# A two-layer mixer, attention and expert kernel: transposes inside products, another order in the first layer, another queue order and another last combination

### Which function is being tuned?

```python
def conv_branch(...):                    # 512 channels, 31 taps
    u = causal_depthwise_conv(a * sigmoid(gate), conv_w, conv_b)
    return silu(layernorm(u, ln_g, ln_b)) @ w_pw

for i in range(2):
    hn = rmsnorm(h, norm_mix_g[i]); proj = hn @ w_in[i]
    g_a, g_b = split(sigmoid(proj[..., c1:]), 2)
    y_a = conv_branch(proj[..., :c0], ...)
    y_b = ssm_branch(proj[..., c0:c1], ...)   # linear recurrence, gelu, gated product
    h = h + (g_a * y_a + g_b * y_b) @ w_out[i]
    h = h + cross_attention(rmsnorm(h, norm_xattn_g[i]), mem_n, ...)
    hn = rmsnorm(h, norm_ffn_g[i])
    h = h + (swiglu(hn, ...) if i == 0 else moe_swiglu(hn, ...))  # top 2 of 8, softmax weights
return rmsnorm(h, final_norm_g)
```

### Which lines change?

The parts are independent of each other. (1) The transposes of the merged halves: the first two of each layer stand inside the product `ya` 1, the other two inside `out` 0, each after four of the tile products of a chunk. (2) At the start of layer 1 the work of the last quarter of the tables (`x_columns`, `responses`, `t_copies`, `t_close`) is spread around the norm and the gate products. (3) The sync engine no longer waits for the scatter ahead of the expert chunks, only ahead of the second expert's rows. ScalarE and VectorE split four half chunks ahead of an expert, not six. (4) The last expert's result isn't stored: TensorE multiplies it with a weighted selection matrix `gT`, straight into four banks; GpSimd adds the rows of the earlier experts while the last one runs. (5) Layer 0: one channel group of four of the convolution goes to TensorE as 31 products with diagonal matrices that ScalarE makes; the rotation tables (`turns`) are made between the quarters of the tables; injections, gates and splits stand in another order, with scratch space of their own.

```diff
-CONV_DVE = CT_
+CONV_DVE = (CT_ - 1, CT_)
+CONV_PE = CT_ - 1
+CV_PARTS = (0, 16, TAPS)
...
 MIX = ([("us",), ("memT",), ("ct",), ("v", 0), ("gx", 0), ("kt", 0), ("v", 1), ("gx", 1), ("kt", 1), ("k", 0, 0), ("k", 0, 1),
-        ("gx", 2), ("kt", 2), ("k", 1, 0), ("k", 1, 1), ("gx", 3), ("kt", 3), ("gt", 0), ("inj",), ("gt", 1), ("gt", 2), ("y",),
-        ("gt", 3), ("yT",), ("zg", 0), ("za", 0), ("mean",), ("zg", 1), ("var",), ("za", 1), ("rs",), ("ln",),
+        ("gx", 2), ("kt", 2), ("k", 1, 0), ("k", 1, 1), ("gx", 3), ("kt", 3), ("inj", 0), ("gt", 0), ("inj", 1), ("gt", 1),
+        ("cv", 0), ("gt", 2), ("y",), ("cv", 1), ("yT",), ("gt", 3), ("zg", 0), ("za", 0), ("mean",), ("zg", 1), ("var",),
+        ("rs",), ("za", 1), ("ln",),
         ("ya", 0), ("ya", 1)],
-       [("us",), ("v", 0), ("inj",), ("v", 1), ("k", 0, 0), ("k", 0, 1), ("gt", 0), ("y",), ("k", 1, 0), ("k", 1, 1), ("yT",),
+       [("us",), ("v", 0), ("inj", 0), ("inj", 1), ("v", 1), ("k", 0, 0), ("k", 0, 1), ("gt", 0), ("y",), ("k", 1, 0), ("k", 1, 1), ("yT",),
         ("gt", 1), ("mean",), ("gt", 2), ("var",), ("gt", 3), ("rs",), ("zg", 0), ("ln",), ("za", 0), ("zg", 1), ("za", 1),
         ("ya", 0), ("ya", 1)])
 BUILD_X, BUILD_C = (5, 7, 9), (6, 8, 10)
...
         cq = gates[:, 1, 1024:2048].rearrange("p (r j s n) -> p r j s n", r=2, j=JQ, s=LC)
-        ttmp = [tp, arena[:, 8192:10240].rearrange("p (i n) -> p i n", i=4)]
+        flat_conv = conv.rearrange("p c n -> p (c n)")
+        ttmp = [[flat_conv[:, 0:512], flat_conv[:, 512:1024], arena[:, 1024:1536], arena[:, 1536:2048]],
+                [arena[:, 8192 + 512 * i:8704 + 512 * i] for i in range(4)]]
+        scratch = [[hn[:, 1, 0:512], hn[:, 1, 512:1024], gates[:, 0, 1024:1536], gates[:, 0, 1536:2048]],
...
             def expert_rows(it):
 
+                sp.wait_ge(slots_filled, 16 * 2 * TT)
                 sp.wait_ge(ga_done, it * 2 + 2)
                 sp.dma_start(xgt, rows[it + 2]).then_inc(xgt_loaded, 16)
                 sp.wait_ge(ye_ready, it * 4 + 1)
                 sp.dma_start(rows[it], ye).then_inc(ye_stored, 16)
-
-            def last_rows(it):
-
-                sp.wait_ge(ye_ready, it * 4 + 1)
-                sp.wait_ge(ye_stored, it * 16)
-                sp.dma_start(rows[it], ye).then_inc(ye_last, 16)
...
-            sp.wait_ge(slots_filled, 16 * 2 * TT)
             all_experts(0)
...
                         order.sort(key=lambda kt: kt[1])
-                    for k, t in order:
+                    for i, (k, t) in enumerate(order):
                         kk = 4 * c + k
+                        if between is not None and (c, i) == (0, 4):
+                            between()
...
+            def merged_columns(l, i0):
+                need(merged_ready, TT)
+                for i in range(i0, i0 + 2):
+                    o = begin(("mT", l, i))
+                    for j in range(2):
+                        for t in range(TT):
+                            ins = pe.transpose(o[:, j * T + t * P:j * T + (t + 1) * P],
+                                               merged[:, t, (2 * i + j) * P:(2 * i + j + 1) * P], ident[:, :])
+                    end(ins)
...
-                transposes([("hT", l, i) for i in range(4)], hn, hn_ready)
                 if l == 1:
                     x_columns(1, 3)
-                    responses(1, 3)
+                transposes([("hT", l, i) for i in range(4)], hn, hn_ready)
                 for kind in ("cg", "ca"):
                     for i in range(2):
                         channel_major([(kind, l, i)], x_hi, x_lo, fresh=(kind == "cg" and i == 0))
                         if l == 0 and (kind, i) == ("cg", 0):
                             parameters()
+                        if l == 1 and (kind, i) == ("cg", 1):
+                            responses(1, 3)
                 for item in MIX[l]:
                     kind = item[0]
...
+                    elif kind == "cv":
+                        if item[1] == 0:
+                            pe.wait_ge(upad_ready, 1)
+                        pe.wait_ge(diag_ready, CV_PARTS[item[1] + 1])
+                        for k in range(CV_PARTS[item[1]], CV_PARTS[item[1] + 1]):
+                            ins = pe.matmul(ps[:, 7, 0:T], diag[k], upad[:, CONV_PE, k:k + T], start=(k == 0),
+                                            stop=(k == TAPS - 1))
+                        ins.then_inc(cv_done, 1)
...
-                        token_major([("ya", l, n, t) for t in range(TT)], u_hi, u_lo, CT_)
-                transposes([("mT", l, i) for i in range(4)], merged, merged_ready)
+                        token_major([("ya", l, n, t) for t in range(TT)], u_hi, u_lo, CT_,
+                                    between=(lambda: merged_columns(l, 0)) if n == 1 else None)
                 for n in range(2):
-                    token_major([("out", l, n, t) for t in range(TT)], x_hi, x_lo, KD, fresh=x_lo_ready if n == 0 else None)
+                    token_major([("out", l, n, t) for t in range(TT)], x_hi, x_lo, KD, fresh=x_lo_ready if n == 0 else None,
+                                between=(lambda: merged_columns(l, 2)) if n == 0 else None)
 
...
+            last = [bank(len(PLAN) + len(RAT) + k) for k in range(2 * TT)]
+            pe.wait_ge(gated_ready, 1)
+            for t in range(TT):
+                ins = pe.transpose(last[3][:, t * P:(t + 1) * P], pickg[:, t, :], ident[:, :])
+            ins.then_inc(gT_done, 1)
+            pe.wait_ge(gT_ready, 1)
+            pe.wait_ge(ye_final, 1)
+            for t in range(TT):
+                for n in range(2):
+                    pe.matmul(last[2 * t + n], gT[:, t, :], ye[:, n * BLK:(n + 1) * BLK], start=True,
+                              stop=True).then_inc(last_done, 1)
...
+            def diagonals(part):
+                for k in range(CV_PARTS[part], CV_PARTS[part + 1]):
+                    w = taps[:, 0, k * CT_ + CONV_PE:k * CT_ + CONV_PE + 1]
+                    nc.scalar.activation(diag[k], ident[:, :], ACT.Copy, scale=w).then_inc(diag_ready, 1)
...
+                    if l == 0:
+                        dve.wait_ge(cv_done, 2)
+                        link(V.tensor_scalar(conv[:, CONV_PE, :], ps[:, 7, 0:T],
+                                             cols[:, 0, ROW_CB + CONV_PE:ROW_CB + CONV_PE + 1], None, ALU.add))
...
                 if l == 0:
-                    dve.wait_ge(powers_ready, 1)
+                    dve.wait_ge(powers_ready, 2)
+                    turns(V, steps.by, settle, 0, (2, 4, 8))
                     for q in range(4):
                         if q > 0:
                             t_close(0, q - 1)
                         x_powers(0, q)
                         c_powers(0, q)
-                        if q < 3:
+                        if q == 0:
+                            turns(V, steps.by, settle, 0, (16,))
+                        elif q == 1:
+                            turns(V, steps.by, settle, 0, (32,))
+                        elif q == 2:
+                            link(V.memset(hs[:, :, :, 0:1], 0.0))
                             conv_taps(10)
                     low(0, 0)
                     low(0, 1)
                     t_close(0, 3)
-                    dve.wait_ge(powers_ready, 2)
                     decays()
+                    states(0, (1, 0))
+                    low(1, 1)
                     dve.wait_ge(gq_stored, 64)
                     dve.wait_ge(cq_stored, 64)
                     dve.wait_ge(tq_stored, 64)
-                    turns(V, steps.by, settle, 0, (2, 4, 8, 16, 32))
-                    low(1, 0)
-                    states(0, (1, 1))
-                    low(2, 0)
-                    states(1, (2, 1))
-                    low(3, 0)
-                    conv_taps(20)
-                    low(3, 1)
+                    states(1, (2, 0))
+                    low(2, 1)
+                    conv_taps(36)
                     to_tokens(0)
                     to_tokens(1)
-                    conv_taps(20)
-                    split.to(splits_before(TRUNK.bound[("zg", l, 0, 1)]))
+                    low(3, 0)
+                    low(3, 1)
                     for i in range(2):
                         y_low(i)
+                    split.to(splits_before(TRUNK.bound[("zg", l, 0, 1)]))
+                    conv_taps(20)
+                    split.to(splits_before(TRUNK.bound[("zg", l, 1, 1)]))
                     conv_done()
+                    center()
+                    split.to(splits_before(TRUNK.bound[("za", l, 1, 1)]))
                     glu(0)
-                    center()
                     variance()
                     scaled()
-                    swished()
+                    swished(("ya", l, 0, 1))
...
+                depthwise(0, 0)
+                depthwise(0, 1)
+                depthwise(1, 0)
+                merged_low(0)
+                merged_low(1)
+                depthwise(1, 1)
```

(97 more changed lines are left out.)

76 lines of the change are left out of this document (52 added, 24 removed).

### What does the profiler show before the change?

The page is one execution under the profiler, slowest core; times in us unless marked ns, Lnnn a source line. Parts: engine busy times, 40 slices in busy tenths (PEclk is TensorE's granted clock), DMA queues, the critical chain, the costliest instruction groups (busy, mean ns, idle before and its releaser), DMA issues.

```text
span 1925.1 us, 25837 instructions
## 1 busy us (share of the span) xinstructions
PE 1774.7 (92%) x8443; PEld 1474.7 (77%) x8443; DVE 1517.3 (79%) x1850; ACT 1126.2 (58%) x1266; POOL 83.0 (4%) x165
## 2 busy tenths in 40 slices
PE   6997668989998999889699999999999999999994
PEld 6586557878887788677588888888888888888883
DVE  5778775576867686654489998999989899999996
ACT  5232324353444124443387888878788787887884
POOL 4010001010101000010200000000000000000001
PEclk9998888999998999999799999999999999999997
DMA  7363434367764446442399999999999999999994
GB/s 233 117 234 132 153 109 142 109 208 241 279 202 154 151 169 227 153 154 88 143 410 404 394 392 376 390 375 373 394 364 399 372 378 399 358 393 381 380 393 152
DMA packets 193949, 523.37 MB, mean 272 GB/s; under 512 B 9400, under 2 KB 56904, under 8 KB 192600
## 3 DMA queue, kind: packets, MB, share of 16 engines
q1 hardware_dynamic: 185600, 495.48, 69.4%
q0 software_dynamic: 7280, 25.73, 3.8%
q10 hardware_dynamic: 1000, 1.27, 0.3%
HBM read 495.19 MB, written 27.26 MB: 271 GB/s over the span
## 4 chain that ended last, share of the span: by engine, by line
PE 81%; DVE 10%; issue 3%; DMA 3%; ACT 3%; POOL 1%; ACTq 0%; DVEq 0%; POOLq 0%; SPq 0%
PE ps L819 22%; PE ps L821 22%; PE ps L820 22%; PE ps L855 3%; PE ps L875 3%; DVE w_lo L685 2%; DVE arena L565 2%; PE ps L1177 1%; PE ps L822 1%; PE ps L823 1%; PE ps L824 1%; ACT w_hi L682 1%; DMA ring<-in_w_in 1%; PE ps L934 1%; PE ps L1071 1%
## 5 line engine op out<-in xcount | busy, mean ns | idle before, releaser
L819 PE MATMUL ps<-w_hi,x_hi 128*128 128x512 f32 x1296 | 514.9, 397 | 41.8 <-DVE w_lo L685 19.4
L820 PE MATMUL ps<-w_lo,x_hi 128*128 128x512 f32 x1296 | 509.4, 393 | 0.0
L821 PE MATMUL ps<-w_hi,x_lo 128*128 128x512 f32 x1296 | 509.2, 393 | 0.0
L706 DVE TENSOR_TENSOR w_lo<-ring,w_hi 128x1024 fp32r<-128x1024 f32 x294 | 340.5, 1221 | 9.8 <-DVE a_lo L2215 5.3
L685 DVE TENSOR_TENSOR w_lo<-ring,w_hi 128x2048 fp32r<-128x2048 f32 x97 | 221.8, 2292 | 128.0 <-ACT w_hi L682 124.7
L819 PEld LDWEIGHTS ps<-w_hi,x_hi 128*128 128x128 f32 x1296 | 246.4, 190 | 96.5 <-issue 19.2
L819 PE MATMUL ps<-w_hi,a_hi 128*128 128x512 f32 x696 | 278.3, 400 | 22.8 <-DVE a_lo L1925 9.4
L703 ACT ACTIVATE w_hi<-ring 128x1024 fp32r<-128x1024 f32 x288 | 286.5, 1056 | 21.6 <-PE ps L821 19.0
L682 ACT ACTIVATE w_hi<-ring 128x2048 fp32r<-128x2048 f32 x97 | 185.5, 1915 | 191.6 <-PE ps L821 119.1
L821 PEld LDWEIGHTS ps<-w_hi,x_lo 128*128 128x128 f32 x1296 | 246.2, 190 | 52.3
L820 PEld LDWEIGHTS ps<-w_lo,x_hi 128*128 128x128 f32 x1296 | 246.8, 190 | 50.2
(11 more groups left out here) (295 smaller groups left out, 1861.0 us busy)
## 6 DMA issues: line engine op xcount, KB each, us to landing
ring<-in_moe_w_gate_up SPq DMA_DIRECT2D x107, 1024.0 KB
trigT<-in_moe_w_gate_up SPq DMA_DIRECT2D x64, 1024.0 KB
ring<-in_moe_w_down SPq DMA_DIRECT2D x40, 1024.0 KB
v<-in_moe_w_gate_up SPq DMA_DIRECT2D x32, 1024.0 KB
trigT<-in_moe_w_down SPq DMA_DIRECT2D x32, 1024.0 KB
ring<-in_w_in SPq DMA_DIRECT2D x28, 1024.0 KB
memT<-in_moe_w_gate_up SPq DMA_DIRECT2D x24, 1024.0 KB
memT<-in_moe_w_down SPq DMA_DIRECT2D x24, 1024.0 KB
```

What stands on the lines that cost most here:

```text
L706: self.eng.tensor_tensor(lo, src, hi.bitcast(F32), ALU.subtract).then_inc(low_done[self.who], 1)
L819: pe.matmul(o, hi, w_h, start=start, stop=False)
L820: pe.matmul(o, hi, w_l, start=False, stop=False)
L821: return pe.matmul(o, lo, w_h, start=False, stop=stop)
```

### How long did it take before?

| | before |
|---|---|
| median of three runs | 1923.78 us |
| profiled execution: its time / its span | 1926.96 / 1925.1 us |
| TensorE busy, all / 0 to 1000 / 1000 to 1900 us | 1774.7 us (92%) / 876.4 us / 898.4 us |
| VectorE, ScalarE busy | 1517.3 (79%), 1126.2 us (58%) |
| 200 to 230 us (layer 0): TensorE, VectorE busy; granted clock | 15.44, 27.28 of 30 us; 0.79 |
| 230 to 260 us: the same | 23.33, 26.20 of 30 us; 0.87 |
| 260 to 280 us: the same | 10.57, 13.04 of 20 us; 0.71 |
| 915 to 957 us (before the experts): the same | 24.34, 17.79 of 42 us; 0.73 |
| 1900 to 1926 us (the end): the same | 0, 11.09 of 26 us; 0.57 |

### What happened to the run time?

The edit saved 1.8% of the run time.

The changed kernel takes 1888.39 us (median of four runs, 1886.35 to 1890.25), against 1923.37 us of the kernel before beside it (1922.18 to 1924.81). The ratio is 0.9818, with a 95% interval of 0.9801 to 0.9835: 35 us faster. The profiled execution took 1890.25 us, its span is 1888.4 us. Both profiled executions (1926.96 us before) took somewhat longer than the medians.

A forecast was written before the change was run, and what follows sets the result against it. TensorE was taken to set the time in the experts, so only its idle stretches could shrink. End 12, handover 12, layer 0 18, transposes 5 and table quarter 2 sum to 49 us, giving 1875 us, range 1860 to 1893 us.

The forecast's parts named there:

- the end: After the last expert: store, gather and additions, some 16 us, become four products and four additions, 4 to 5; gain about 12 us.
- layer 0: In the first layer, 37.5 us of TensorE's waits are for VectorE; a net gain of 18 us was taken.
- the handover: Before the experts: TensorE's 12.7 us wait for the fourth chunk's low part goes, bar a split remainder; about 11 us, 12 summed.
- the transposes: Merged halves in both layers: about 2 us of waiting per layer goes, with some clock effect; together 5 us.
- 31 taps: In the first layer's convolution: the change takes these from VectorE, saving it roughly 12 us.
- partly fill gaps: In the first layer: TensorE's 31 small added products, some 13 us, would go partly into its idle time.
- into its looser time: In the first layer: the rotation tables move to where VectorE is less busy; no separate figure given.
- the low clock: Beside the wait for the fourth chunk before the experts: perhaps 2 us more gained.
- runs under the last expert: GpSimd's part was placed beneath the final expert's run; no cost was given.
- the last table quarter: Layer 1, behind the norm: gives 2 us.
- The way that the prediction gave for a slower kernel: Products make TensorE wait 30 us more; four half chunks cost 3 us at each of eight experts; 1930 us, slower 0.03.
- The other part of that way: In the first layer: 31 products fall where TensorE is the limit; the new order makes it wait 30 us more for VectorE.

### Why was the prediction right in its direction and range, and where its steps missed?

The forecast was 1875 us, in a range of 1860 to 1893 us, with 0.95 for faster. The kernel took 1888.39 us: faster, and inside the range near its upper end. 35 us were gained where 49 were forecast. That it stayed inside was the width of the range: the end was oversized, a loss in the last expert wasn't forecast, and layer 0 came out near its figure for another reason than the one given.

**The main cause.** The change takes waits for VectorE and for weights out of TensorE's idle stretches, since inside the experts there was nothing to win: TensorE's idle time falls from 150.4 to 103.9 us, and its work grows by 9.8 us. The largest single part are layer 0's rotation tables. Made in one piece they held VectorE for 13.5 us (139.3 to 152.8 us) right ahead of the states. Put back there alone, in the changed kernel, they make it 1903.22 us: 12 to 15 us of the 35. Moved away from there alone, in the kernel before, they make it 1916.12 us and not 1926.09 us. Next is the early queue of weight chunks at the handover to the experts, 10.7 us in the trace, which all went when the sync engine waited for GpSimd's scatter again. The end gives 6.7 us and the transposes 4.1 us over both layers. Against these stands a loss of 6.8 us in the last expert, which was not forecast.

**Layer 0: the sum held, its reason did not.** The forecast was 18 us: 31 taps, some 12 us, taken from VectorE, 31 small products on TensorE that "partly fill gaps", and the tables moved "into its looser time" without a figure of their own. Measured were 22.6 us up to the first attention scores, 20.6 us without the transposes' 2.0 us, each good to some 4 us between executions. With all taps back on VectorE the kernel took 1891.84 us, 3.5 us more, and the stretch from the states to the layer norm was some 2 to 3 us longer. The 31 products cost TensorE 13.8 us (7.07 and 6.70 us in the trace after) in a stretch where it is now the limit: it was busy for all of the 40 us from 160 to 200 us.

The failed step is that these products "partly fill gaps". With the taps on VectorE, TensorE was idle for 12 of 55 us (145 to 200 us) and VectorE for none; with the products on TensorE its idle time was 2.7 us. The move mostly carried the limit from one engine to the other. That 18 us came near what was measured is partly luck: the part it leaned on gave 2 to 3.5 us, and the tables gave 12 to 15 us. The sum of waits that it started from, 37.5 us, already holds the transposes' 2.0 us, and leaves out 5.2 us of waiting for the signal behind the taps, of which 2.1 us are left.

**The tables pay best with the new order.** Moved alone in the kernel before, they gave 10.0 us (9.0 us up to the first attention scores in the trace), less than the 12 to 15 us that they are worth in the changed kernel. There VectorE stood idle for 11.7 us ahead of the states, because the old order put a split ahead of them whose high part was not yet made; the new order puts the first states ahead of that split. How the rest of layer 0's gain divides between single moves in the order wasn't tried.

**The handover: right mechanism, a little oversized.** The forecast was that the 12.7 us wait for the fourth chunk goes but for a small remainder, 11 us, and perhaps 2 us from the low clock; 12 us went into the sum. The wait fell by 9.2 us, since 3.5 us are left for the split of that chunk. The other 1.5 us is busy time of the same products, 99.9 us in place of 101.4 us. The granted clock rose with it, from 0.89 to 0.92, and fell back to 0.89, with 103.2 us busy, when the wait for the scatter was put back; so it is in all likelihood the clock.

**The end: right mechanism, mis-sized.** The forecast was that the store, the gather and the additions after the last expert, some 16 us, become four products and four additions of 4 to 5 us, a gain of 12 us. It took 9.6 us from the last addition of the expert's result to the last addition into h, in place of 16.3 us, and gained 6.7 us. The forecast counted its 16 us from TensorE's last expert product, but from there to the last addition it is 17.7 us (1898.4 to 1916.1 us); 16 us fits the distance from VectorE's addition. Two terms were missing. VectorE reaches its signal, which stands behind its loop and a branch, 2.8 us after its last addition; with TensorE waiting for the additions' own count, which leaves out the case of more than 128 tokens for one expert, that delay went, and the kernel took 1885.33 us. And a product was priced at about 0.7 us, as an addition. The trace has eight matmul records for four products, 5.6 us at a granted clock of 0.68, 1.4 us each.

**The last expert: a cost that was missed.** The forecast said that GpSimd's part, scaling the earlier experts' rows and adding them to h, "runs under the last expert", and gave it no cost. GpSimd is off the path, but its eight scalings and additions (29 us of work, between 1784.7 and 1814.6 us) slow VectorE's low parts from 1.22 us to as much as 1.72 us on average, single ones to 3.4 us, and VectorE had little to spare: 34.1 of 36 us busy in that expert before. TensorE waited, and the expert was 6.8 us longer. With the arithmetic left out and the gathers kept, the low parts took 1.22 us again, the expert was as long as before, and the kernel took 1882.66 us. Which of the two GpSimd operations costs how much wasn't tried apart.

The Trainium skill, GPSIMD Engine Reference, section 8 "Key points", states that GpSimd shares its SBUF interfaces with VectorE, with contention for VectorE instructions in a 2-port mode or with two SBUF inputs. The trace agrees in the second case: the low parts, with both inputs in SBUF, slow down, and VectorE's operations with one input in PSUM stay at 680 and 685 ns on average.

**Transposes and the table quarter.** The forecast for standing the transposes inside the products was 5 us over both layers; with them in one piece again, layer 0 was 2.0 us and layer 1 2.1 us longer. Spreading the last table quarter around the norm of layer 1 was given 2 us; the start of layer 1 up to its first product of v is 1.0 us shorter (572.46 to 625.72 us, against 594.43 to 648.74 us).

The way that the prediction gave for a slower kernel, four half chunks ahead in place of six costing 3 us an expert, did not come: from the first expert's transposes of its product to the last expert's both kernels took the same 828.6 us (983.88 to 1812.47 us, and 947.08 to 1775.70 us). The other part of that way, products falling where TensorE is the limit, did come, and took back most of what the taps gave.

### What carries over to other kernels?

Work that is put on an idle engine under a busy stretch is not free by being off the path: look at how full the engine is that feeds the stretch, and at whether both work on operands in SBUF, as they did here. Moving work from one engine to another pays little when the receiving one is then full, as with the 31 products. Moving table building away from ahead of a dependent chain was worth more here, since its inputs were ready earlier and VectorE had time for it there. A signal that stands behind a loop comes later than the instruction it speaks for; with the count on the instruction itself the waiting products started 0.14 us behind it. Before a trace is read to a microsecond, look at how much two executions of the same stretch differ.

### What did the runs show of the hardware?

- A VectorE subtraction with both inputs in SBUF (128 x 1024) takes 1.22 us alone and up to 1.72 us on average while GpSimd scales and adds 128 x 1024 tiles. It is not slowed evenly: single ones took 1.21, 1.54, 2.05 or 3.4 us, and the two of 3.4 us started just behind a GpSimd addition. Operations with an input in PSUM (128 x 512) stayed at 0.67 to 0.69 us, four of them within such additions.
- GpSimd needs 4.4 to 4.8 us for a 128 x 1024 scaling by a column under that load, and 2.65 us for an addition of the same size, the one with more tensor inputs being the faster. How long the scaling takes beside an idle VectorE isn't shown.
- Between the last instruction of its loop and the signal behind the loop and a branch VectorE spent 2.8 us.
- A plain float32 product of 128 x 128 with 128 x 512 shows as two matmul records; four such products took 5.6 us at a granted clock of 0.68.
